# Cached key pages of layer two: four loads moved into layer one's down projection, four spread behind weight pieces

### What is the reference?

```python
def swiglu(h, w_up, w_down):
    g, u = jnp.split(h @ w_up, 2, axis=-1)
    return (jax.nn.silu(g) * u) @ w_down           # w_up 1024 x 5632, w_down 2816 x 1024

def gather_paged(cache_layer, page_table, new, pad):
    past = cache_layer[page_table].reshape(n_dec, -1, MOBA_HEADS, MOBA_DH).astype(new.dtype)
    return jnp.concatenate([past, new, zeros], axis=1)

for i in range(DEPTH):                             # 4 layers
    kind, j = i % 3, i // 3
    hp, hs = rms_norm(xp, norm_mix[i]), rms_norm(xs, norm_mix[i])
    if kind == 0: ...                              # spatial gating
    elif kind == 1: ...                            # gated linear attention
    else:
        qp, kp, vp = moba_qkv(hp, w_in_c[j])
        op = moba_attention(qp, kp, vp, pos_p, rel_bias)
        qs, kn, vn = moba_qkv(hs, w_in_c[j])
        os_ = moba_attention(qs, gather_paged(cache_k[j], page_table, kn, pad),
                             gather_paged(cache_v[j], page_table, vn, pad), pos_s, rel_bias)
        mp, ms = op.reshape(...) @ w_out_c[j], os_.reshape(...) @ w_out_c[j]
    xp, xs = xp + mp, xs + ms
    xp = xp + swiglu(rms_norm(xp, norm_ffn[i]), w_up[i], w_down[i])
    xs = xs + swiglu(rms_norm(xs, norm_ffn[i]), w_up[i], w_down[i])
```

### What does the change do?

Key pages 0 to 3 are now loaded in layer one's down projection, one each behind weight pieces 4, 6, 8 and 10 of its 12. Pages 4 to 7 are loaded one each behind pieces 2, 3, 4 and 5 of layer two's input projection; the wait for the last matmul of the down projection stays ahead of page 4. All loads stay on SyncE's queue and go into the same slots.

```diff
             elif name == ("down", 1):
                 for i in range(n):
-                    body(i, 0, lambda sp, piece: sp_samples(sp, piece + FC))
+                    body(i, 0, sp_down_samples)
...
+        def sp_down_samples(sp, piece):
+
+            sp_samples(sp, piece + FC)
+            sp_early_keys(sp, piece)
+
...
-        def sp_keys(sp, piece):
-
-            if piece == 0:
+        EARLY_PAGES = {4: 0, 6: 1, 8: 2, 10: 3}
+        KEY_PAGES = {2: (4,), 3: (5,), 4: (6,), 5: (7,)}
+
+        def sp_early_keys(sp, piece):
+
+            if piece == 4:
                 sp.wait_ge(table_landed, 16)
                 sp.wait_ge(al_done, ph[("mix", 1)]["act"] + DC)
-                for n in range(4):
-                    load_page(sp, n)
+            if piece in EARLY_PAGES:
+                load_page(sp, EARLY_PAGES[piece])
+
+        def sp_keys(sp, piece):
+
             if piece == 2:
                 sp.wait_ge(mm_done, 2 * IN2["piece"])
-                for n in range(4, PAGE_SLOTS):
-                    load_page(sp, n)
+            for n in KEY_PAGES.get(piece, ()):
+                load_page(sp, n)
             if piece >= 8:
```

### What did one profiled run look like?

The page is one execution under the profiler, slowest core; times in us unless marked ns, Lnnn a source line. Parts: engine busy times, 40 slices in busy tenths (PEclk is TensorE's granted clock), DMA queues, the critical chain, the costliest instruction groups (busy, mean ns, idle before and its releaser), DMA issues.

```text
span 1580.4 us, 32294 instructions
## 1 busy us (share of the span) xinstructions
PE 1536.9 (97%) x12484; PEld 1497.0 (95%) x12484; DVE 1053.1 (67%) x1640; ACT 804.5 (51%) x1297; POOL 105.9 (7%) x137
## 2 busy tenths in 40 slices
PE   7999999999999999999999799999999999999998
PEld 6999999999998899999989589999999999999998
DVE  5578756666566577775579757665567786576654
ACT  5566535444443456564345555444465754454442
POOL 1000011000220010000220010000210001200000
PEclk9999999999999999999999799999999999999999
DMA  5444455555555348886669625555554445555552
GB/s 194 160 161 137 161 186 187 178 176 174 185 178 182 118 148 275 292 273 207 233 236 319 229 93 180 176 177 180 185 195 161 136 161 171 176 187 186 179 173 102
DMA packets 268086, 292.67 MB, mean 185 GB/s; under 512 B 6068, under 2 KB 260404, under 8 KB 267982
## 3 DMA queue, kind: packets, MB, share of 16 engines
q1 hardware_dynamic: 264860, 283.32, 53.9%
q0 software_dynamic: 2544, 7.83, 1.4%
q10 hardware_dynamic: 578, 0.08, 0.0%
HBM read 282.99 MB, written 8.22 MB: 184 GB/s over the span
## 4 chain that ended last, share of the span: by engine, by line
PE 88%; DVE 5%; ACT 3%; issue 2%; DMA 1%; SPq 0%; DVEq 0%; ACTq 0%
PE banks L502 27%; PE banks L504 26%; PE banks L506 26%; DVE wlo L476 2%; ACT whi L468 2%; PE banks L969 1%; PE banks L1453 1%; PE banks L960 1%; DVE prod L2134 1%; DMA raw<-in_w_in_c 1%; PE banks L2238 0%; PE banks L2275 0%; DMA raw<-in_w_in_a 0%; PE banks L523 0%; PE banks L2217 0%
## 5 line engine op out<-in xcount | busy, mean ns | idle before, releaser
L468 ACT ACTIVATE whi<-raw 128x1024 fp32r<-128x1024 f32 (+1 forms) x480 | 500.9, 1045 | 619.9 <-PE banks L506 538.9
L476 DVE TENSOR_TENSOR wlo<-raw,whi 128x1024 fp32r<-128x1024 f32 (+1 forms) x480 | 581.3, 1213 | 330.3 <-ACT whi L468 329.6
L502 PE MATMUL banks<-xh,whi 128*128 128x264 f32 x2560 | 741.7, 290 | 5.8 <-DVE xl L624 5.0
L504 PE MATMUL banks<-xl,whi 128*128 128x264 f32 x2560 | 727.3, 284 | 0.0
L506 PE MATMUL banks<-xh,wlo 128*128 128x264 f32 x2560 | 726.8, 284 | 0.0
L502 PEld LDWEIGHTS banks<-xh,whi 128*128 128x128 f32 x2560 | 484.3, 189 | 9.9 <-DVE xl L624 5.9
L504 PEld LDWEIGHTS banks<-xl,whi 128*128 128x128 f32 x2560 | 484.8, 189 | 0.8 <-issue 0.5
L506 PEld LDWEIGHTS banks<-xh,wlo 128*128 128x128 f32 x2560 | 481.9, 188 | 0.0
L502 PE MATMUL banks<-acth,whi 128*128 128x264 f32 x1216 | 345.6, 284 | 1.5 <-DVE actl L1711 1.5
L504 PE MATMUL banks<-actl,whi 128*128 128x264 f32 x1216 | 344.8, 284 | 0.0
L506 PE MATMUL banks<-acth,wlo 128*128 128x264 f32 x1216 | 344.3, 283 | 0.0
(11 more groups left out here) (328 smaller groups left out, 1051.5 us busy)
## 6 DMA issues: line engine op xcount, KB each, us to landing
raw<-in_w_up SPq DMA_DIRECT2D x88, 1024.0 KB, 4.9
raw<-in_w_in_a SPq DMA_DIRECT2D x48, 1024.0 KB, 5.1
raw<-in_w_down SPq DMA_DIRECT2D x32, 1024.0 KB, 5.0
raw<-in_w_out_a SPq DMA_DIRECT2D x24, 1024.0 KB, 5.0
raw<-in_w_down SPq DMA_DIRECT2D x16, 768.0 KB, 4.3
raw<-in_w_in_b SPq DMA_DIRECT2D x12, 1024.0 KB, 5.2
raw<-in_w_in_c SPq DMA_DIRECT2D x12, 1024.0 KB, 5.7
states<-in_state_gla SPq DMA_DIRECT2D x8, 512.0 KB, 6.5
```

The lines of the kernel that those rows point to most:

```text
L468: act.activation(whi[:, slot, 0:k, side], raw[:, slot, 0:k, side], ACT.Copy)\
L476: dve.tensor_tensor(wlo[:, slot, 0:k, side], raw[:, slot, 0:k, side], whi[:, slot, 0:k, side].bitcast(F32), ALU.subtract)\
L502: pe.matmul(bank[:, 0:TOK], whi[:, slot, c, side], rh[:, c0 + c, :], start=(c0 + c == 0), stop=False)
L504: pe.matmul(bank[:, 0:TOK], whi[:, slot, c, side], rl[:, c0 + c, :], start=False, stop=False)
```

### What were the times without the change?

| | before |
|---|---|
| time, median of 3 runs | 1587.96 us (1585.24 to 1589.5) |
| profiled execution: its own time, its span | 1582.16 us, 1580.4 us |
| TensorE matmul (PE) busy | 1536.9 us, 97% of the span |
| VectorE (DVE) busy | 1053.1 us, 67% |
| ScalarE (ACT) busy | 804.5 us, 51% |
| granted TensorE clock, mean | 0.992 |
| DMA, mean over the span | 185 GB/s |

### What did the forecast say?

The prediction took TensorE to bound the kernel nearly everywhere. At the layer-two boundary, 3.5 us of idle time and 2.4 us of clock sum to 5.9 us saved, giving 1582.1 us, 8 times in 10 between 1579.0 and 1586.5 us.

### What happened to the run time?

The kernel needs nearly the same time, 0.42% less.

| | before | after |
|---|---|---|
| median, same chip, 13 runs each | 1585.07 us (1582.05 to 1589.5) | 1578.42 us (1575.95 to 1581.73) |
| ratio after / before | | 0.9958 (95%: 0.9948 to 0.9968) |
| profiled execution: own time, span | 1582.16 us, 1580.4 us | 1579.57 us, 1577.8 us |
| granted clock, mean | 0.992 | 0.991 |

The kernel is faster by 0.42%, which is 6.7 us of 1585.07, with an interval from 5.1 to 8.2 us.

What follows compares the result with a forecast made beforehand.

Steps and rivals of the forecast that it cites:

- the late piece: Layer two's input projection: second weight piece, issued behind four key pages, takes 9.05 us to land; TensorE waits for chunks.
- The sum of the gain: Boundary into layer two: 3.5 us of idle time plus 2.4 us of clock, 5.9 us saved.
- the clock: After the layer-two boundary gap: granted clock of 0.50, then 0.85, costs 2.4 us, which should come back.
- The idle term: Boundary into layer two: TensorE's idle time falls from 4.05 us to the other boundary's 0.51 us, 3.5 us saved.
- the model: Boundary into layer three, built alike without pages: second piece lands in 6.63 us, TensorE idle 0.51 us, clock 1.00.
- The early pages: Layer one's down projection: four pages of 0.5 MB, one to every second weight piece, fit; nothing charged.
- The case that the forecast named for a slower kernel: Down projection: four stalls of some 2.5 us, each with 2.4 us of clock, about 1602 us; slower by over 0.3%: 0.05.

### Why the gain came as forecast in mechanism and the time fell below the range

**Main cause: the order in the queue.** Before, the second weight piece of layer two's input projection stood behind four key pages in the one transfer queue, and that cost 6.1 us. With only these four pages moved one weight piece back, so that they follow the second piece, and nothing loaded early or spread, the stretch around the boundary took 38.97 us, exactly as with the change, against 45.04 before. With the early loads alone it took 38.97 us too, and the whole kernel 0.9957 of the time before (0.9942 to 0.9972). With the spreading of pages 4 to 7 alone it took 46.06 us, and the whole kernel 0.999 of the time before (0.9978 to 1.0003): no gain is shown for that half of the change.

**How the late piece became a gap, as forecast.** The prediction said that ScalarE and VectorE split this piece, in program order, ahead of the last chunks of the new input, so that TensorE waits for the chunks and not for the weights. The traces bear it out: TensorE's waits there were for the new input, 4.0 us in all before and 0.2 us after. Before, the piece was issued at 779.45 us, 2.2 us after VectorE had freed its slot at 777.27, and took 9.05 us; with the change it is issued as the slot comes free and takes 4.96 us. Counted from the free slot it lands 6.3 us sooner, of which 1.1 us is slack, as ScalarE then still waits that long for TensorE before it splits the piece. A piece that is as late in mid projection costs nothing: with pages 4 to 7 together behind the third piece, ScalarE waited 5.15 us for the fourth and TensorE was idle for none of it. This fits that only at the boundary new input stands behind a split.

**The sum of the gain was nearly right.** The forecast put 3.5 us on idle time and 2.4 us on the clock, 5.9 in all. The traces give 3.88 us and 2.19 us, 6.07 in all; the two errors have opposite signs and partly cancel, which is luck. The timed difference is 6.7 us (5.1 to 8.2). The idle term was short because the boundary into layer three, with 0.51 us of idle time, was taken as the model; the gap left after the change is 0.17 us. At the boundary into layer two the second piece now lands in 4.96 us, not in the 6.63 us of the model.

**The clock came back as forecast.** It was 0.50 and then 0.85 after the gap before, and is 1.00 now. The Trainium skill, page "TensorE: Matmul & The Clock Gate", section "HAM oscillation — how this bites in real kernels", says that a wait for data can throttle the clock again, so that the next matmuls start slow. The traces agree where the gap had a wait of 3.6 us (0.50 after it). Not every gap did this: with two of the four pages kept ahead of the piece, two waits of at most 0.8 us left the clock at 1.00.

**The early pages cost nothing, as forecast.** TensorE is busy 10.00 of 10.00 us in the down projection with them, at a transfer share of up to 0.87. The case that the forecast named for a slower kernel, that each early page makes a weight piece late enough to stop TensorE, did not occur.

**The step that failed: the level from which the gain was taken.** The forecast subtracted 5.9 us from 1587.96 us, the median of three runs, which gave 1582.1 us, and put the low end of the range at 1579.0, 3.1 us below that. Thirteen runs of the same kernel gave 1585.07 us. The measured time is 1578.42 us. Of the 3.7 us by which it was missed, 2.9 are this level and 0.8 the size of the gain. From 1585.07 the same sum gives 1579.2 us, inside the range that was given. The warning was in the table: the profiled execution of the kernel before took 1582.16 us, 5.8 us below the median of three and outside their range, so the range for the new time had to hold that spread of the base as well as the doubt about the gain.

**Where that spread comes from.** It goes with the granted clock. Of 27 other timed runs of the kernel before, the eight with a mean clock of 0.992 took 1582.6 to 1585.2 us, and the nine with 0.989 or less took 1586.7 to 1591.4 us. The profiles show stretches that can differ so. In the recurrence of layer one, long before the change acts, the granted clock between 480 and 500 us was 1.00 in the profiled execution before and 0.74 in the one after, with 17.65 and 17.66 us of busy PE and a wait of TensorE of 2.4 and 2.3 us; there the second one fell from 0.4 to 5.1 us behind. Profiles of three other variants show 0.91 between 540 and 560 us, where the kernel before shows 1.00. Such stretches account for the small difference of 2.6 us between the two profiled spans. Which stretches lose the clock in the timed runs, and what sets it off, is open; no clock is known for the three runs behind 1587.96 us.

### What carries over to other kernels?

In a queue that serves in order, put what is needed next ahead of what is needed later: at a stage boundary, bulk loads belong behind the piece that gates the engines there, and that alone may bring all that an earlier load would. Look for such a piece where an engine has to do two jobs in program order, since a transfer that is 5 us late elsewhere may cost nothing. When the expected gain is a few tenths of a per cent, take the level from many runs, or forecast the ratio; and count the clock that a gap costs beside its idle time.

### What did the runs show of the hardware?

- Transfers ahead in the queue delay one behind them, and hardly the other way round. The same 1 MB piece took 9.05 us with four pages of 512 KB ahead of it, 8.34 with two, 4.96 with no page ahead, and 5.30 with four right behind it. The Trainium skill, page "DMA: Bandwidth & Descriptors", section "Queues, rings and completion order", says that each transfer engine consumes its descriptors in ring order. These four numbers agree.
- TensorE's clock fell to its lower level (0.50, 1.2 GHz) at a boundary with one wait of 3.6 us and stayed at the upper one with two waits of at most 0.8 us; of the 6.07 us that the gap cost, 2.19 are left for the clock.
- The granted clock of one and the same stretch of 20 us, with the same busy time and a wait of TensorE of 2.3 to 2.4 us in it, was 1.00 in five profiled executions and 0.74 in the sixth. With the spreading of pages 4 to 7 alone it was 0.50 between 552 and 554 us, though PE was busy 28.00 of the 28 us from 536 to 564 us. So the length of TensorE's waits did not decide alone.
